# Projecting and keeping 1038 of 1056 columns in the convolution and gate stages of a hybrid decoder layer

**Profile.** How to read it: one execution, slowest core, us unless ns; L and a number is a source line. 1 busy time by engine, 2 the same in 40 slices (tenths; PEclk the granted TensorE clock), 3 DMA queues, 4 the chain that set the end, 5 groups by cost and what they waited for, 6 DMA issues and landing times.

```text
span 1846.6 us, 29264 instructions
## 1 busy us (share of the span) xinstructions
PE 1773.5 (96%) x10989; PEld 1670.6 (90%) x10989; DVE 1070.5 (58%) x1786; ACT 564.2 (31%) x791; POOL 617.4 (33%) x287
## 2 busy tenths in 40 slices
PE   6889999999998899999899999999999999999998
PEld 5858999999998677777799999999999999999998
DVE  5469999998999345554443344444444444444444
ACT  5665552322112355554212232112112112112110
POOL 3304751553876232121221224223223223223220
PEclk9999999999999799999999999999999999999999
DMA  5221112113774322232343212112112012112102
GB/s 190 59 84 35 45 45 84 58 58 131 254 230 154 115 63 69 61 84 71 122 142 108 81 69 69 46 35 59 43 34 67 35 34 68 34 34 68 35 11 97
DMA packets 58508, 146.89 MB, mean 80 GB/s; under 512 B 14602, under 2 KB 14730, under 8 KB 58298
## 3 DMA queue, kind: packets, MB, share of 16 engines
q1 hardware_dynamic: 54082, 130.46, 22.4%
q10 hardware_dynamic: 3632, 11.12, 1.6%
q0 software_dynamic: 720, 4.33, 0.6%
HBM read 126.09 MB, written 19.89 MB: 79 GB/s over the span
## 4 chain that ended last, share of the span: by engine, by line
PE 61%; issue 13%; POOL 9%; DVE 9%; ACT 6%; DMA 1%; SPq 0%; ACTq 0%; DVEq 0%; POOLq 0%
PE PS L531 16%; PE PX L967 13%; PE PS L919 9%; PE PS L874 5%; POOL WLO L1432 4%; PE PS L785 4%; PE PS L855 3%; PE PS L755 2%; PE PX L768 2%; DVE S L1748 2%; POOL DLO L1574 2%; POOL TG L1570 2%; DVE M L1746 2%; DVE LD L1728 2%; PE PS L634 1%
## 5 line engine op out<-in xcount | busy, mean ns | idle before, releaser
L1432 POOL TENSOR_TENSOR WLO<-WRAW,WHI 128x1024 fp32r<-128x1024 f32 x102 | 254.8, 2498 | 568.4 <-ACT WHI L1009 568.3
L531 PE MATMUL PS<-XH,WHI 128*128 128x352 f32 x984 | 321.1, 326 | 13.6 <-POOL WLO L1432 12.3
L919 PE MATMUL PS<-X2H,WHI 128*128 128x344 f32 (+1 forms) x1032 | 330.4, 320 | 0.3 <-POOL WLO L1432 0.3
L919 PE MATMUL PS<-X2L,WHI 128*128 128x344 f32 (+1 forms) x1032 | 330.4, 320 | 0.0
L919 PE MATMUL PS<-X2H,WLO 128*128 128x344 f32 (+1 forms) x1032 | 330.0, 320 | 0.0
L531 PE MATMUL PS<-XL,WHI 128*128 128x352 f32 x984 | 319.1, 324 | 0.0
L531 PE MATMUL PS<-XH,WLO 128*128 128x352 f32 x984 | 319.0, 324 | 0.0
L531 PEld LDWEIGHTS PS<-XH,WHI 128*128 128x128 f32 x984 | 186.2, 189 | 23.9 <-POOL WLO L1432 13.2
L1748 DVE MATCH_REPLACE8 S<-M,S 128x1024 f32<-128x1024 f32 (+3 forms) x224 | 205.9, 925 | 0.0
L1746 DVE MAX8 M<-S 128x8 f32<-128x1024 f32 (+3 forms) x224 | 200.7, 931 | 0.4
L1933 DVE TENSOR_TENSOR HX<-HX,PX 128x344 f32<-128x344 f32 x264 | 135.3, 513 | 108.3 <-PE PX L967 108.3
(11 more groups left out here) (275 smaller groups left out, 2998.3 us busy)
## 6 DMA issues: line engine op xcount, KB each, us to landing
WRAW<-wtiles SPq DMA_DIRECT2D x103, 512.0 KB, 3.6
KR<-cache_k SPq DMA_DIRECT2D x64, 256.0 KB, 3.0
RING<-cache_v SPq DMA_DIRECT2D x64, 256.0 KB, 2.9
DRAW<-wdown SPq DMA_DIRECT2D x11, 1024.0 KB, 4.9
gates<-EV ACTq DMA_DIRECT2D x13, 528.0 KB, 4.1
XT<-xT SPq DMA_DIRECT2D x8, 528.0 KB, 9.1
SGA<-gates SPq DMA_DIRECT2D x8, 528.0 KB, 3.5
SGC<-gates SPq DMA_DIRECT2D x8, 528.0 KB, 4.4
```

The costliest lines, as they stand in the source:

```text
L531: last = nc.tensor.matmul(PS[b][:, c, 0:CH], w[b][:, kk, :], x[:, kk, c * CH:(c + 1) * CH], start=(kk == 0 and p == 0), stop=(kk == kn - 1 ...
L919: last = nc.tensor.matmul(PS[b][:, c, 0:n], w[b][:, kk, :], x[:, kk, t0 + c * n:t0 + (c + 1) * n], start=(kk == 0 and p == 0), stop=(kk == ...
L1432: nc.gpsimd.tensor_tensor(WLO[b][:, :, :], WRAW[b][:, :, :], WHI[b][:, :, :].bitcast(F32), ALU.subtract).then_inc(w_lo[b], 1)
```

**Old kernel.**

- median of 3 runs: 1849.03 us (1847.82 to 1849.94)
- the profiled execution: its own time, span: 1848.69 us, 1846.6 us
- TensorE matmul busy: 1773.5 us, 96%
- VectorE busy: 1070.5 us, 58%
- GpSimd busy: 617.4 us, 33%
- ScalarE busy: 564.2 us, 31%
- mean granted TensorE clock: 0.986
- DRAM read, written: 126.09 MB, 19.89 MB

**Reference program.**

```python
xn = rms_norm(x, attn_norm_w)
q, k, v, qi, ki, wi, cx, cb, cc, ga, gc = jnp.split(xn @ w_in, split_at, axis=-1)
...
attn = attend(q, k, v, qi, wi, ki).reshape(B, T, ATTN_DIM)
u_hist = jnp.concatenate([conv_prev.astype(x.dtype), cc * cx], axis=1)
conv_out = cb * causal_dwconv(u_hist, conv_w)
conv_state = u_hist[:, -(CONV_WIDTH - 1):]
mixed = jax.nn.sigmoid(ga) * (attn @ w_o_attn) + jax.nn.sigmoid(gc) * (conv_out @ w_o_conv)
h = x + mixed @ w_merge
...
return y, k, v, ki, conv_state, ffn_state
...
y_prompt = hp[:, N_META:]
```

**Change tried.** The tiles of the convolution (12) and of the gates (2 early ones and 14) are projected for columns 10 to 1047 alone, three chunks of 346 columns in place of 352. Their evictions, the convolution's arithmetic, the stores to DRAM, the loads from it and the splits of the loaded convolution result cover the same 1038 columns. Keys, queries, values and the index tiles keep 1056. No instruction is added or taken away, and no wait is changed.

```diff
--- before.py
+++ after.py
@@ -448,7 +448,7 @@
             sp.wait_ge(c_dma, 64)
             sp.wait_ge(a_qk, 3 * NU + NB)
             for j in range(4):
-                sp.dma_start(CRAW[j][:, :], conv_d[j, :, :]).then_inc(co_in[j], 16)
+                sp.dma_start(CRAW[j][:, C0:T], conv_d[j, :, C0:T]).then_inc(co_in[j], 16)
             sp.wait_ge(a_qk, 4 * NU)
             load(N_O, 1)
             load(N_O + 1, 0)
@@ -466,8 +466,8 @@
 
                 if not first:
                     sp.wait_ge(o_mix, m + a - 1)
-                sp.dma_start(SGA[a][:, :], gates_d[ds(m + a, 1), :, :].rearrange("a p t -> p (a t)")).then_inc(sg_in[a], 16)
-                sp.dma_start(SGC[a][:, :], gates_d[ds(m + a + 8, 1), :, :].rearrange("a p t -> p (a t)")).then_inc(sg_in[a], 16)
+                sp.dma_start(SGA[a][:, C0:T], gates_d[ds(m + a, 1), :, C0:T].rearrange("a p t -> p (a t)")).then_inc(sg_in[a], 16)
+                sp.dma_start(SGC[a][:, C0:T], gates_d[ds(m + a + 8, 1), :, C0:T].rearrange("a p t -> p (a t)")).then_inc(sg_in[a], 16)
 
             for a in range(2):
                 out_tiles(0, a, True)
@@ -518,7 +518,7 @@
 
         @block.tensor
         def _(pe):
-            def proj(b, k, xh, xl, mid=None, extra=None, kn=KD, mid1=None):
+            def proj(b, k, xh, xl, mid=None, extra=None, kn=KD, mid1=None, t0=0, n=CH):
 
                 pe.wait_ge(w_lo[b], k + 1)
                 if not (isinstance(k, int) and k == 0):
@@ -528,7 +528,7 @@
                 for c in range(NCH):
                     for kk in range(kn):
                         for p, (w, x) in enumerate(((WHI, xh), (WHI, xl), (WLO, xh))):
-                            last = nc.tensor.matmul(PS[b][:, c, 0:CH], w[b][:, kk, :], x[:, kk, c * CH:(c + 1) * CH],
+                            last = nc.tensor.matmul(PS[b][:, c, 0:n], w[b][:, kk, :], x[:, kk, t0 + c * n:t0 + (c + 1) * n],
                                                     start=(kk == 0 and p == 0), stop=(kk == kn - 1 and p == 2))
                     if c == 0 and mid:
                         mid()
@@ -614,8 +614,8 @@
                                             start=(s == 0), stop=(s == NS - 1))
                 last.then_inc(di_mm, 1)
 
-            proj(1, 1, XH, XL)
-            proj(0, 2, XH, XL)
+            proj(1, 1, XH, XL, t0=C0, n=CW)
+            proj(0, 2, XH, XL, t0=C0, n=CW)
 
             pe.wait_ge(i_lo, 6)
             pe.wait_ge(qs_pad, 4)
@@ -722,7 +722,7 @@
                 last.then_inc(q_t, 1)
 
             for j in range(12):
-                proj(1 - j % 2, 8 + (j + 1) // 2, XH, XL)
+                proj(1 - j % 2, 8 + (j + 1) // 2, XH, XL, t0=C0, n=CW)
                 if j == 0:
                     spread_rms(8)
                 if j == 1:
@@ -733,8 +733,8 @@
                     spread_rms(j - 2)
 
             with pe.Fori(1, 8) as i:
-                proj(1, 13 + i, XH, XL)
-                proj(0, 14 + i, XH, XL)
+                proj(1, 13 + i, XH, XL, t0=C0, n=CW)
+                proj(0, 14 + i, XH, XL, t0=C0, n=CW)
 
             pe.wait_ge(ps_free[1], 21)
             pe.wait_ge(ps_free[0], 22)
@@ -1043,9 +1043,9 @@
 
                 act.wait_ge(mm[b], k + 1)
                 dst = EARLY[1 - b]
-                nc.scalar.activation(v3(dst[:, :]), ps_all[b], ACT.Sigmoid).then_inc(ps_free[b], 1)
+                nc.scalar.activation(v3(dst[:, C0:T]), ps_c[b], ACT.Sigmoid).then_inc(ps_free[b], 1)
                 act.wait_ge(ps_free[b], k + 1)
-                act.dma_start(gates_d[1 - b, :, :], dst[:, :]).then_inc(g_dma[b], 16)
+                act.dma_start(gates_d[1 - b, :, C0:T], dst[:, C0:T]).then_inc(g_dma[b], 16)
 
             def swap(dst, src, done):
 
@@ -1207,7 +1207,7 @@
                             if not (first and a == 0):
                                 act.wait_ge(c_dma, 16 * j)
                             for w in range(3):
-                                nc.scalar.activation(TC[w][:, :], U[:, w:w + TP], ACT.Copy,
+                                nc.scalar.activation(TC[w][:, C0:T], U[:, C0 + w:T + w], ACT.Copy,
                                                      scale=WV[:, ds(W_CW + 3 * j + w, 1)]).then_inc(c_t, 1)
                             act.wait_ge(c_t, 4 * j + 3)
                             for w in range(2):
@@ -1226,7 +1226,7 @@
                             else:
                                 act.wait_ge(c_out, j)
                         dst = (EV[0], EV[1], CB)[q]
-                        nc.scalar.copy(v3(dst[:, :]), ps_all[b]).then_inc(ps_free[b], 1)
+                        nc.scalar.copy(v3(dst[:, C0:T]), ps_c[b]).then_inc(ps_free[b], 1)
 
             for i in range(2):
                 conv(i, i == 0)
@@ -1243,9 +1243,9 @@
                 if dst is None:
                     dst = EV[b]
                     act.wait_ge(g_dma[b], 16 * i)
-                nc.scalar.activation(v3(dst[:, :]), ps_all[b], ACT.Sigmoid).then_inc(ps_free[b], 1)
+                nc.scalar.activation(v3(dst[:, C0:T]), ps_c[b], ACT.Sigmoid).then_inc(ps_free[b], 1)
                 act.wait_ge(ps_free[b], k + 1)
-                act.dma_start(gates_d[ds(2 * i + (1 - b), 1), :, :].rearrange("a p t -> p (a t)"), dst[:, :]).then_inc(done or g_dma[b], 16)
+                act.dma_start(gates_d[ds(2 * i + (1 - b), 1), :, C0:T].rearrange("a p t -> p (a t)"), dst[:, C0:T]).then_inc(done or g_dma[b], 16)
 
             def head_parts(i, e):
 
@@ -1350,7 +1350,7 @@
             act.wait_ge(v_saved, 32)
             for j in range(4):
                 act.wait_ge(co_in[j], 16)
-                nc.scalar.copy(COH[:, j, :], CRAW[j][:, :]).then_inc(co_h, 1)
+                nc.scalar.copy(COH[:, j, C0:T], CRAW[j][:, C0:T]).then_inc(co_h, 1)
             for t in range(NB):
                 act.wait_ge(at_t, t + 1)
                 w = P if t < 8 else NMETA
@@ -1477,7 +1477,7 @@
             pool.wait_ge(ds_mm, 1)
             pool.wait_ge(ki_saved, 16)
             pool.wait_ge(r_rc, 4)
-            nc.gpsimd.memset(U[:, 0:2], 0.0).then_inc(pool_step, 1)
+            nc.gpsimd.memset(U[:, C0:C0 + 2], 0.0).then_inc(pool_step, 1)
 
             for i in range(2):
                 for a in range(2):
@@ -1492,16 +1492,16 @@
                             pool.wait_ge(ps_free[b], k + 1)
                             if j >= 1:
                                 pool.wait_ge(c_t, 4 * j)
-                            nc.gpsimd.tensor_tensor(U[:, 2:TP + 2], EV[0][:, :], EV[1][:, :], ALU.mult).then_inc(c_u, 1)
+                            nc.gpsimd.tensor_tensor(U[:, C0 + 2:T + 2], EV[0][:, C0:T], EV[1][:, C0:T], ALU.mult).then_inc(c_u, 1)
                     pool.wait_ge(c_t, 4 * j + 4)
-                    nc.gpsimd.tensor_tensor(TC[0][:, :], TC[0][:, :], TC[1][:, :], ALU.add).then_inc(pool_step, 1)
+                    nc.gpsimd.tensor_tensor(TC[0][:, C0:T], TC[0][:, C0:T], TC[1][:, C0:T], ALU.add).then_inc(pool_step, 1)
                     pool.wait_ge(pool_step, st + 1)
-                    nc.gpsimd.tensor_tensor(TC[0][:, :], TC[0][:, :], TC[2][:, :], ALU.add).then_inc(pool_step, 1)
+                    nc.gpsimd.tensor_tensor(TC[0][:, C0:T], TC[0][:, C0:T], TC[2][:, C0:T], ALU.add).then_inc(pool_step, 1)
                     pool.wait_ge(pool_step, st + 2)
                     pool.wait_ge(ps_free[b], k + 1)
-                    nc.gpsimd.tensor_tensor(TC[0][:, :], TC[0][:, :], CB[:, :], ALU.mult).then_inc(c_out, 1)
+                    nc.gpsimd.tensor_tensor(TC[0][:, C0:T], TC[0][:, C0:T], CB[:, C0:T], ALU.mult).then_inc(c_out, 1)
                     pool.wait_ge(c_out, j + 1)
-                    pool.dma_start(conv_d[j, :, :], TC[0][:, :]).then_inc(c_dma, 16)
+                    pool.dma_start(conv_d[j, :, C0:T], TC[0][:, C0:T]).then_inc(c_dma, 16)
 
             pool.wait_ge(r_nrm, 9)
             pool.dma_start(io["o_k"], QKT[:, 0:4, :]).then_inc(k_saved, 16)
@@ -1555,7 +1555,7 @@
 
             lo(1, 21)
             pool.wait_ge(co_h, 3)
-            nc.gpsimd.tensor_tensor(COL[:, 2, :], CRAW[2][:, :], COH[:, 2, :].bitcast(F32), ALU.subtract).then_inc(co_lp, 1)
+            nc.gpsimd.tensor_tensor(COL[:, 2, C0:T], CRAW[2][:, C0:T], COH[:, 2, C0:T].bitcast(F32), ALU.subtract).then_inc(co_lp, 1)
             pool.wait_ge(d_at, 1)
             lo(0, 22)
             for n in range(N_O + 2, N_UP + 1):
@@ -1841,7 +1841,7 @@
 
             for j in (0, 1, 3):
                 dve.wait_ge(co_h, j + 1)
-                nc.vector.tensor_tensor(COL[:, j, :], CRAW[j][:, :], COH[:, j, :].bitcast(F32), ALU.subtract).then_inc(co_l, 1)
+                nc.vector.tensor_tensor(COL[:, j, C0:T], CRAW[j][:, C0:T], COH[:, j, C0:T].bitcast(F32), ALU.subtract).then_inc(co_l, 1)
             for t in range(NB):
                 dve.wait_ge(at_h, t + 1)
                 w = P if t < 8 else NMETA
```

**Predicted.** The prediction took TensorE to bound the convolution stage, with most of the gate stage paced by VectorE. Its terms, 2.0 + 0.2 + 0.5 + 0.1 = 2.8 us of gain, gave 1846.2 us, between 1843.2 and 1849.3 us.

**Effect.** The kernel needs nearly the same time, 0.18% less.

| | before | after |
|---|---|---|
| median of 17 runs | 1848.68 us (1847.38 to 1852.72) | 1846.07 us (1843.56 to 1849.13) |
| the profiled execution: its own time, span | 1848.69 us, 1846.6 us | 1846.34 us, 1844.3 us |

The ratio of after to before is 0.9982, with a 95% interval of 0.9975 to 0.9989: the kernel became faster by 0.18%, 3.3 us, with an interval of 2.0 to 4.6 us. The ratio is that of the means, 1849.03 and 1845.70 us; the medians lie 2.6 us apart. The forecast was 2.8 us.

What follows compares the result with a forecast made beforehand.

Steps and rivals of the forecast that it cites:

- The convolution stage sets the end through the key loads: Convolution stage: its tiles count, since VectorE stands still 8.8 us until the first key product, whose pages load after the store.
- 0.18 us a tile: Convolution tiles: gain taken for each narrower tile; eleven ahead of the last multiplication of EV give 2.0 us.
- scaling by columns: Convolution tiles: 6 of 352 columns fewer would give 0.20 us a tile.
- upper bound of 0.30 us: Convolution tile against 72 merge-stage matmuls, 11.72 against 11.42 us; the full 0.30 us for 14 tiles would give 4.5 us.
- The work behind the tiles: Multiplications, scalings and additions behind the convolution tiles, 2.48 us each on GpSimd, lose 1.7% of their length, 0.2 us together.
- Most gate tiles off the path: Gate stage: VectorE's search and reductions pace it; faster gate tiles only lengthen TensorE's 5.5 us wait.
- The two early gate tiles: Early gate tiles: the chain around them runs through ScalarE, not TensorE, so they count for nothing.
- The last three gate tiles: Last 216 matmuls of the gate stage, 37.31 us, on the path again: 0.5 us gained.
- the longer wait: Ahead of the last three gate tiles: could cost 2.1 us at low clock; with 3 us from slower stores, 1851.3 us.
- The split of the loaded convolution result: Split of the convolution result after its load: 0.1 us gained.
- The four terms that the forecast counted: Convolution tiles 2.0 us, work behind them 0.2, last three gate tiles 0.5, split of the loaded convolution result 0.1.

**Why the prediction was right in its sum, and which of its terms were off.**

The prediction was 1846.2 us for a median of 1846.07, or 2.8 us of gain for a measured 3.3 us (2.0 to 4.6). That the two times agree so closely is luck in part: the forecast started from a median of three runs, 1849.03 us, and from that of seventeen, 1848.68 us, the same 2.8 us would have given 1845.9 us. Of 28 narrower tiles it counted 14.

**Main cause.** The gain comes from TensorE's shorter convolution tiles and, for a smaller part, from the last three gate tiles behind TensorE's own wait. Eleven convolution tiles lie ahead of the last multiplication of EV (the product of the two evicted factors of the convolution's input), and together they take 1.2 us less; the last store and the loads of key pages hand this on to VectorE, which had been idle there for 8.8 us. With the matmuls alone put back to 352 columns, and every eviction, vector operation, store and load left at 1038, the kernel took 1849.5 us against 1849.41 us of the kernel before on the same chip (ratio 1.0005, 0.9995 to 1.0015): the gain was gone. That kernel read its 352 columns from the new starts, which cost it 0.11 us a tile beside the kernel before, 1.0 us up to that multiplication; so the run shows that TensorE's part of the change is large enough to undo the whole gain, but does not measure what the shorter evictions, additions and transfers are worth; the trace puts this at 0.17 us up to the last store. With the convolution's part of the change alone it took 1846.72 us against 1848.7, 1.8 us less (ratio 0.999, 0.998 to 0.9999).

**The convolution stage sets the end through the key loads: right.** With its tiles cut by another 16 columns a chunk the kernel took 1840.62 us, 5.5 us below the changed kernel; the first key product came 6.3 us earlier, 0.6 us of which that execution had ahead of the stage. With 64 columns less it took 1838.5 us, only 7.6 us below, and VectorE's waits for key products were down to 0.7 us. What TensorE saves there is worth something only as long as VectorE waits for those products.

**0.18 us a tile: mis-sized, it was 0.11 us.** Eleven convolution tiles were to give 2.0 us. They went from 11.72 to 11.61 us, and from the start of the first to the multiplication of EV the trace shows 135.29 us in place of 136.46, 1.17 us less. The forecast lay near a scaling by columns, 0.20 us, below an upper bound of 0.30 us taken from the merge stage, where 72 of 504 matmuls of 346 columns take 11.42 us. Only 0.11 of these 0.30 us are width: with the same 346 columns, read from the same columns of the same buffers, a tile still takes 11.61 us in the convolution stage. Of the 0.19 us between the stages, 0.10 are one matmul: the first of a convolution tile, behind the small matmuls, is followed by the next after 0.27 us in place of 0.16. The other 0.09 us are a matter of counting: a piece of the chain ends with the whole of its last matmul, 0.32 us, twice the distance from start to start, and this end is counted in every convolution tile but once for seven tiles of the merge stage. Behind the first matmul the distances are equal in both stages, 158.5 and 158.6 ns, against 160.0 ns in the kernel before. The scaling by columns was too high too, since the change also moved the start of each read. With the new starts, going from 346 to 330 columns gave 0.52 us a tile (0.45 ns a column and matmul) and going back to 352 columns cost 0.22 us (0.51 ns); but 352 columns from the new starts took 11.83 us where 352 from the old ones took 11.72. So 6 columns were worth 0.22 us and the new starts took 0.11 us of it back. With 346 columns the old starts gave 11.65 us, 0.04 us worse than the new ones, so the start has no price of its own: it depends on the width as well. Why is not settled.

**The work behind the tiles: 0.2 us forecast, 0.2 to 0.6 us seen.** Multiplication, scalings and additions up to the store gave 0.17 us, as forecast. Two further stretches, from the store to the first key product and from there to TensorE's restart, were shorter by 0.19 and 0.21 us; they hold a load that landed in 5.22 us in place of 5.42, while in the five other traces that show it on the path the same load took 4.65 to 5.85 us; two executions do not tell a cause from chance here.

**Most gate tiles off the path: right.** TensorE's wait for the weight split grew from 5.5 to 6.4 us, and with gate tiles narrower by another 64 columns a chunk the kernel took 1846.61 us, no faster than the changed kernel, with 26.8 us of TensorE waiting for weight splits. The two early gate tiles gave nothing either: from the second rotation to the first score matmul the trace shows 13.02 us before and 12.98 after.

**The last three gate tiles: 0.5 us forecast, 1.14 us in the trace, of which 0.4 us are columns.** Behind its wait TensorE restarts at 1.2 GHz: over the first 3 us the granted clock is 0.50 in both kernels, and 6 us behind the restart it is 1.00. In the trace of the kernel before 17 matmuls ran at that clock, in that of the changed kernel 12; one at 1.2 GHz takes 0.29 us from start to start, one at 2.4 GHz 0.16. With the convolution's part alone, these three tiles had their old 352 columns and still took 36.56 us in place of 37.31, because there, too, only 12 ran at 1.2 GHz. Between that and the changed kernel (36.17 us, also 12 matmuls at 1.2 GHz) lie 0.39 us, and these are the columns. The number of matmuls at 1.2 GHz varied between 12 and 20 over the seven traces with such a restart: 12 and 17 behind waits of 5.5 us, 20, 15 and 12 behind waits of 6.3 and 6.4. So the longer wait, which the prediction named as a danger, neither cost nor gave anything that can be seen; the 0.67 us are chance of one execution. By the Trainium skill, "TensorE: Matmul & The Clock Gate", section "What's actually happening", the hardware's watch on TensorE's activity is free-running and does not start with the kernel, so that the same kernel shows different numbers of matmuls at 1.2 GHz; 12 and 17 of them behind equal waits agree with that.

**The split of the loaded convolution result: right.** Around it 0.16 us were gained for a forecast 0.1.

Taken together, the trace's stretches behind the first convolution tile give 3.16 us, and with that tile 3.28; without the 0.67 us of clock they give 2.6 us, beside a forecast of 2.8. The four terms that the forecast counted gave 1.9 us of this (1.17 by the tiles, 0.17 behind them, 0.39 by the last gate tiles, 0.16 around the split), and small differences in stretches that it did not count made up for part of the rest. The sum came out well in part because errors cancelled. What stays open is how much of these, 0.19 and 0.21 us ahead of TensorE's restart and 0.25 us between the gates and the output projection, where no code on the path changed, is more than chance: single executions of one kernel scatter over 5 us.

**What to carry to other kernels.**

Before counting saved columns, ask for each tile what its end releases: here 14 of 28 tiles were off the path, 11 of them because they only lengthened a wait, and the others were worth something only up to another engine's idle time. Take the price of a smaller tile from a neighbour with the same interruptions and the same start of the read, since trimming a range at the front also shifts where every chunk begins, and compare distances from start to start: the length of a piece of the chain counts the end of its last matmul once, however many tiles it holds. When a gain of a few tenths of a per cent is read from two traces, compare the number of slow-clock matmuls behind each wait first.

**What the runs showed of the hardware.**

The price of a matmul's columns depended on where the read begins. For 72 matmuls of fp32r between the same small matmuls, at a granted clock of 1.00 (2.4 GHz): 352 columns from 0, 352 and 704 took 11.72 us, 352 from 10, 356 and 702 took 11.83, 346 from the latter 11.61, 346 from the former 11.65, and 330 from 10, 340 and 670 took 11.09. The first of these 72, behind small matmuls, was followed by the next after 264 ns, the others after 158.5 ns on average at 346 columns. At 1.2 GHz 352 columns take 293 ns from start to start and 346 take 288, which is one column a cycle; by the Trainium skill, "TensorE: Matmul & The Clock Gate", section "Back-to-back issue gap", this is the rule for the slow clock, and the trace agrees. For the fast clock the same section gives the isolated gap as columns divided by 2.4 plus 2.5 ns, an estimate of 149 ns for 352 columns; the trace shows 160 ns, each with a weight load of its own, and the measurement decides.
